# Down projection of eight experts: weight tiles made stationary, the product turned back by transposes

## Chip, core and metric

The kernel runs on one core of a Trainium2 chip. The metric is the device time of one execution in microseconds (us); the profile is one more execution, taken by the hardware profiler. TensorE (PE) multiplies; its weight loads are shown as an engine of their own (PEld), since they run beside the matmuls. VectorE is DVE, ScalarE is ACT, GpSimd is POOL, and SP issues the transfers.

## What is computed

A two-layer decoder trunk for 256 prompt tokens and 8 sample tokens (264 in all), model width 1024. The change lies in the mixture of experts of layer 1: each token goes to two of eight SwiGLU experts of width 1536.

```python
def moe_swiglu(x, router, w_gu, w_dn):
    logits = jnp.einsum('btd,de->bte', x, router).astype(jnp.float32)
    top_v, top_i = lax.top_k(logits, TOP_K)
    top_w = jax.nn.softmax(top_v, axis=-1)
    comb = jnp.einsum('btk,btke->bte', top_w, jax.nn.one_hot(top_i, N_EXPERTS, dtype=jnp.float32)).astype(x.dtype)
    out = jnp.zeros_like(x)
    for e in range(N_EXPERTS):
        out = out + comb[..., e:e + 1] * swiglu(x, w_gu[e], w_dn[e])
    return out
```

`swiglu(x, w_gu, w_dn)` is `(silu(g) * u) @ w_dn`; the change is in this last product.

## The kernel before

Activations lie transposed: partitions are model columns, the free axis is tokens. Every expert has 96 slots (`CAP`); `gather` collects its tokens' columns with a one-hot matrix, and `scatter` adds its product back to `h`. For each expert:

- **Gate and up** (`gate_up`, L848 to L850): 12 units of 1 MB fp32 weights, each split into an fp16 high part by ACT (`hi_gu`, L944) and an fp16 rest by DVE (`lo_gu`, L1271). A unit is 48 matmuls with 128x128 fp16 weights stationary and 96 columns moving.
- **SwiGLU**: ACT takes a tanh of the gate (`gates`, L1201, 128x384 from PSUM), DVE multiplies (`gate`, `hidden_e`), and the result `hid_e` is 12 chunks of 128 x 96, fp32.
- **Down** (`down`, L863): 6 calls with 1 MB of fp32 weights each. Stationary is a chunk of `hid_e` (128 x 96), moving are 512 columns of weights; the product has slots on partitions and fills PSUM banks 2 and 3 of `aux`, one for each half of the model columns. A call is 4 matmuls, and TensorE makes two passes of each fp32 matmul, each with a weight load of its own: 8 passes.
- **Evacuation** at the end of the expert: ACT scales a half by the slots' routing weights into an fp16 high part (L1234), and DVE makes the fp16 rest (`expert_out`, L1788), which signals `ys_ready`.
- **Scatter** (`scatter`, L809 and L810): for each of 8 chunks of model columns two fp16 matmuls of 264 tokens into bank 0 or 1 of `aux`; DVE adds the bank to `h` (`add_scattered`, L1756; for the last expert L1831).

The order of work is written out by hand, for every engine alike: `for e in range(-1, NE)`, and in it `for g in range(6)`. Step g of turn e does two gate/up units of expert e+1 and one down call of expert e. The scatter of expert e-1 lies in steps 0 and 1, the gather of expert e+2 in step 2, its `by_token` transposes in step 3. In the last turn (e = 7) there are no gate/up units left. Banks 0 and 1 of `aux` are handed out in turn, in the order of the table `FILL`: who fills number k waits until k-2 has been emptied (`fill_done`).

Weights are loaded by SP, six slots ahead for gate and up and five for down; a down slot is refilled when `dn_mm` says that its call is done (L382).

Of the kernel before, what the change touches and what calls it, by code (L numbers as in the profile page):

```python
# [77 lines left out]
def aux_fills():  # L78

    order = [("g", 0, i) for i in range(4)] + [("t", 0, 0)]  # L80
    for e in range(-1, NE):
        if e >= 1:
            order += [("s", e - 1, c) for c in range(C)]
        if 1 <= e + 2 < NE:
            order += [("g", e + 2, i) for i in range(4)] + [("t", e + 2, 0)]
    return {key: k for k, key in enumerate(order)}

# [4 lines left out]
def program(nc, a, o):  # L92

    ctx = ExitStack()
    with ctx:
# [97 lines left out]
        sel_t = [gb_flat[:, 2 * D + i * T:2 * D + (i + 1) * T] for i in range(3)]  # L193
        mask_t, cum = var[0:NE, :], rtmp[0:NE, :]
        cmp_a, cmp_b = (x[:, 0:3 * NE * NE].rearrange("p (t m o) -> p t m o", t=3, m=NE) for x in (std, rstd))

# [42 lines left out]
        csl_ready = sem("csl_ready")  # L239
        ys_ready = sem("ys_ready")  # L240
        sp_sel, sp_gat, sp_x, sp_csl = sem("sp_sel"), sem("sp_gat"), sem("sp_x"), sem("sp_csl")
# [263 lines left out]
        def _(pe):  # L505
# [294 lines left out]
            def by_token(e):  # L800
# [3 lines left out]
                last.then_inc(full, 1)  # L804

            def scatter_into(bank, e, c):
                pe.wait_ge(ys_ready, 2 * e + c // 4 + 1)
                rows_to = sel_t[e % 3][0:CAP, :]
                nc.tensor.matmul(bank[:, 0:T], ye[0:CAP, 0, c * P:(c + 1) * P], rows_to, start=True, stop=False)  # L809
                return nc.tensor.matmul(bank[:, 0:T], ye[0:CAP, 1, c * P:(c + 1) * P], rows_to, start=False, stop=True)  # L810
# [42 lines left out]
            def down(i):  # L853

                e, g = i // DN_U, i % DN_U
                pe.wait_ge(d_loaded[i % D_SLOTS], 16 * (i // D_SLOTS + 1))
                pe.wait_ge(hid_e_ready, BLOCKS * e + g // 2 + 1)
                if g == 0 and e:
                    pe.wait_ge(ys_ready, 2 * e)
                w = d_slot[i % D_SLOTS].rearrange("p (c m) -> p c m", c=2)  # L860
                end = g == DN_U - 1
                for half, k in [(h, k) for h in range(2) for k in range(2)] if end else [(h, k) for k in range(2) for h in range(2)]:
                    last = nc.tensor.matmul(aux[0:CAP, 2 + half, :], hid_e[:, 2 * g + k, :],  # L863
                                            w[:, k, half * 512:(half + 1) * 512], start=(2 * g + k == 0),
                                            stop=(2 * g + k == EC - 1))
                    if end and half == 0 and k == 1:
                        last.then_inc(y_half, 1)
                last.then_inc(dn_mm, 1)
# [4 lines left out]
            for e in range(-1, NE):  # L873
                for g in range(DN_U):
                    if e + 1 < NE:
                        gate_up((e + 1) * GU_U + 2 * g)
                        gate_up((e + 1) * GU_U + 2 * g + 1)
                    if e >= 1 and g < 2:
                        scatter(e - 1, (4 * g, 4 * g + 1))
                    if e + 2 < NE and g == 2:  # L880
                        gather(e + 2, 0)
                        gather(e + 2, 1)
                    if e + 2 < NE and g == 3:
                        by_token(e + 2)
                    if e >= 0:
                        down(e * DN_U + g)
                    if e >= 1 and g < 2:
                        scatter(e - 1, (4 * g + 2, 4 * g + 3))
                    if e + 2 < NE and g == 2:
                        gather(e + 2, 2)  # L890
                        gather(e + 2, 3)

            k = FILL["t", NE - 1, 0]
            pe.wait_ge(fill_done[k % 2], k // 2 + 1)
# [21 lines left out]
        def _(act):  # L916
# [278 lines left out]
            def gates(block, half):  # L1195

                act.wait_ge(gu_mm, BLOCK * block + BLOCK)
                if block and block % BLOCKS == 0:
# [3 lines left out]
                                     scale=0.5 * UNSCALE).then_inc(tanh_done, 1)  # L1202

            for g in range(4):
                gathered(0, g)
            by_token(0)
            for e in range(-1, NE):
                for g in range(DN_U):
                    if e + 2 < NE and g == 3:
# [10 lines left out]
                    if e + 2 < NE and g == 2:  # L1220
                        gathered(e + 2, 0)
                        gathered(e + 2, 1)
                    if e + 2 < NE and g == 3:
                        by_token(e + 2)
                    if e == NE - 1 and g in (2, 3, 4):
                        hi(N_PLE[1] + g - 2)
                if e >= 0:
                    act.wait_ge(csl_ready, e + 1)
# [16 lines left out]
        def _(vec_e):  # L1245
# [538 lines left out]
            def expert_out(e, half):  # L1784

                vec_e.wait_ge(yh_ready, 2 * e + half + 1)
                s = slice(half * 512, (half + 1) * 512)
# [7 lines left out]
            for e in range(-1, NE):  # L1795
                for g in range(DN_U):
                    first = (e + 1) * GU_U + 2 * g + SLOTS
                    if g == 0 and 2 <= e + 2 < NE:
                        one_hot(e + 2)
                    if g == 3 and e + 2 < NE:  # L1800
# [3 lines left out]
                    if e >= 1 and g < 2:  # L1804
                        add_scattered(e - 1, 4 * g)
                        add_scattered(e - 1, 4 * g + 1)
                    if first + 1 < GU_ALL:
                        lo_gu(first + 1)
                    if e + 1 < NE:
# [7 lines left out]
                        if g == 5:  # L1817
                            hidden_e(block, 0)
                    if e >= 1 and g < 2:
                        add_scattered(e - 1, 4 * g + 2)  # L1820
                        add_scattered(e - 1, 4 * g + 3)
                    if e == NE - 1 and g in (2, 3, 4):
                        lo(N_PLE[1] + g - 2)
                if e >= 0:
                    expert_out(e, 0)
                    expert_out(e, 1)
                if e + 1 < NE:
                    hidden_e(BLOCKS * (e + 2) - 1, 1)
            for c in range(C):
                vec_e.wait_ge(sc_full, c + 1)  # L1830
# [35 lines left out]
```

## Time and profile before

| | |
|---|---|
| median of 3 runs | 1201.35 us (1200.68 to 1204.06) |
| the profiled execution's own time | 1200.85 us |
| its span, first to last instruction | 1199.2 us |
| PE busy, DVE busy, ACT busy | 97%, 73%, 52% of the span |
| experts' stage | about 749 to 1146 us of the span |
| mean granted TensorE clock | 0.993 |

The span is what the trace covers; 1.65 us of the profiled execution lie outside of it. A busy PE is not PE at its peak: a matmul's record lasts until its results have landed, so that successive records overlap. How fast matmuls follow each other is seen in their starts, or in the chain of work that ended last, which counts each only until the next one starts.

### The profile page before, as it was taken

The page shows a single profiled execution, that of the slowest core. Times are in us where ns is not written, and L with a number is a line of the kernel's source. Part 1 is how long each engine was busy: PE and PEld are TensorE (multiplying, and loading weights), DVE is VectorE, ACT ScalarE, POOL GpSimd, SP SyncE. Part 2 cuts the span into 40 slices and gives each one's busy share as a digit, 9 for nine tenths or more (in the row PEclk, how much of TensorE's full clock was granted, in tenths as well). Part 3 has the DMA queues.
Part 4 walks back from the last instruction along what each step waited for, and adds up shares of the span by engine and source line. Part 5 has one row for each costly group of instructions (what it writes and reads, how often), then busy time and mean ns, then how long its engine had stood idle before and what let it go on. Part 6 is the DMA issues. An engine that isn't in the chain of part 4 may idle for free.

```text
span 1199.2 us, 27341 instructions
## 1 busy us (share of the span) xinstructions
PE 1168.0 (97%) x11977; PEld 933.3 (78%) x11977; DVE 870.7 (73%) x962; ACT 628.7 (52%) x613; POOL 26.7 (2%) x60
## 2 busy tenths in 40 slices
PE   7999999999999999899999997999999999999998
PEld 4888888878888888688888884877777777777456
DVE  5986886877666568994988676777676676767465
ACT  4555744455555446447564436765555555654232
POOL 4000001000000001000001000000000000000000
PEclk8999999999999999999999998999999999999999
DMA  9665665636656554365575555999999999999501
GB/s 268 215 210 178 200 210 190 195 121 211 209 183 202 195 193 147 117 204 184 177 228 193 183 204 188 395 397 408 385 382 377 398 378 377 397 376 330 206 1 37
DMA packets 171067, 289.31 MB, mean 241 GB/s; under 512 B 5195, under 2 KB 132187, under 8 KB 170954
## 3 DMA queue, kind: packets, MB, share of 16 engines
q1 hardware_dynamic: 169242, 283.71, 66.8%
q0 software_dynamic: 1728, 4.16, 1.2%
q8 instruction: 78, 1.28, 0.4%
q14 instruction: 19, 0.16, 0.0%
HBM read 286.53 MB, written 1.52 MB: 240 GB/s over the span
## 4 chain that ended last, share of the span: by engine, by line
PE 89%; DVE 8%; ACT 2%; issue 1%; DMA 0%; ACTq 0%; SPq 0%; DVEq 0%
PE acc L556 16%; PE acc L558 16%; PE acc L557 16%; PE aux L863 14%; PE acc L848 6%; PE acc L850 5%; PE acc L849 5%; PE acc L541 2%; PE acc L548 2%; PE acc L542 2%; PE aux L792 1%; DVE wl L1265 1%; DVE xb L1345 1%; PE aux L645 1%; DVE sa L1293 1%; DVE rstd L1326 1%
## 5 line engine op out<-in xcount | busy, mean ns | idle before, releaser
L556 PE MATMUL acc<-xn,wh 128*128 128x264 f16 x1424 | 393.0, 276 | 2.2 <-DVE wl L1265 2.2
L558 PE MATMUL acc<-xn,wl 128*128 128x264 f16 x1424 | 393.0, 276 | 0.0
L557 PE MATMUL acc<-xn,wh 128*128 128x264 f16 x1424 | 393.0, 276 | 0.0
L1265 DVE SCALAR_TENSOR_TENSOR wl<-raw,wh 128x2048 f16<-128x2048 f32 x124 | 283.5, 2289 | 104.9 <-ACT wh L935 104.3
L935 ACT ACTIVATE wh<-raw 128x2048 f16<-128x2048 f32 x124 | 235.6, 1903 | 0.1
L848 PE MATMUL acc<-ga,wh 128*128 128x96 f16 x1536 | 199.8, 206 | 1.7 <-issue 1.1
L849 PE MATMUL acc<-ga,wh 128*128 128x96 f16 x1536 | 199.7, 206 | 0.0
L850 PE MATMUL acc<-ga,wl 128*128 128x96 f16 x1536 | 199.7, 206 | 0.0
L1271 DVE SCALAR_TENSOR_TENSOR wl<-raw,wh 128x2048 f16<-128x2048 f32 x64 | 144.3, 2287 | 60.6 <-ACT wh L944 60.6
L944 ACT ACTIVATE wh<-raw 128x2048 f16<-128x2048 f32 x64 | 122.1, 1910 | 101.0 <-PE acc L850 97.3
L556 PEld LDWEIGHTS acc<-xn,wh 128*128 128x128 f16 x1424 | 139.3, 98 | 23.4 <-ACT wh L935 2.5
L849 PEld LDWEIGHTS acc<-ga,wh 128*128 128x128 f16 x1536 | 150.4, 98 | 8.5 <-issue 8.3
L848 PEld LDWEIGHTS acc<-ga,wh 128*128 128x128 f16 x1536 | 150.5, 98 | 7.8 <-issue 7.6
L557 PEld LDWEIGHTS acc<-xn,wh 128*128 128x128 f16 x1424 | 139.3, 98 | 21.1
L558 PEld LDWEIGHTS acc<-xn,wl 128*128 128x128 f16 x1424 | 139.3, 98 | 20.9
L850 PEld LDWEIGHTS acc<-ga,wl 128*128 128x128 f16 x1536 | 150.4, 98 | 0.0
L979 ACT ACTIVATE ot<-acc 128x528 f32<-128x528 f32 x47 | 28.6, 609 | 124.3 <-PE acc L558 97.3
L1271 DVE SCALAR_TENSOR_TENSOR wl<-sa,wh 128x2048 f16<-128x2048 f32 x16 | 36.7, 2292 | 32.7 <-ACT wh L944 32.7
L944 ACT ACTIVATE wh<-sa 128x2048 f16<-128x2048 f32 x16 | 30.6, 1911 | 25.8 <-PE acc L850 25.7
L556 PE MATMUL acc<-w,wh 128*128 128x264 f16 x144 | 39.7, 276 | 0.0
L557 PE MATMUL acc<-w,wh 128*128 128x264 f16 x144 | 39.7, 276 | 0.0
L558 PE MATMUL acc<-w,wl 128*128 128x264 f16 x144 | 39.7, 276 | 0.0
(279 smaller groups left out, 1647.8 us busy)
## 6 DMA issues: line engine op xcount, KB each, us to landing
raw<-in_moe_w_gu SPq DMA_DIRECT2D x64, 1024.0 KB, 10.3
raw<-in_w_in SPq DMA_DIRECT2D x56, 1024.0 KB, 5.1
raw<-in_ffn_w_gu SPq DMA_DIRECT2D x24, 1024.0 KB, 5.2
sa<-in_moe_w_gu SPq DMA_DIRECT2D x16, 1024.0 KB, 9.2
xb<-in_moe_w_gu SPq DMA_DIRECT2D x16, 1024.0 KB, 10.7
raw<-in_ffn_w_dn SPq DMA_DIRECT2D x12, 1024.0 KB, 5.2
ya<-in_moe_w_dn SPq DMA_DIRECT2D x10, 1024.0 KB, 7.9
sg<-in_moe_w_dn SPq DMA_DIRECT2D x10, 1024.0 KB, 7.4
```

The lines of the kernel that those rows point to most:

```text
L556: nc.tensor.matmul(bank, hi, x[:, 0, x0 + k, :], start=(k == 0), stop=False)
L557: nc.tensor.matmul(bank, hi, x[:, 1, x0 + k, :], start=False, stop=False)
L558: last = nc.tensor.matmul(bank, lo, x[:, 0, x0 + k, :], start=False, stop=(k == k_chunks - 1))
L848: nc.tensor.matmul(bank, hi, x[:, 0, k, :], start=first, stop=False)
L849: nc.tensor.matmul(bank, hi, x[:, 1, k, :], start=False, stop=False)
L850: last = nc.tensor.matmul(bank, lo, x[:, 0, k, :], start=False, stop=end)
L863: last = nc.tensor.matmul(aux[0:CAP, 2 + half, :], hid_e[:, 2 * g + k, :], w[:, k, half * 512:(half + 1) * 512], start=(2 * g + k == 0), s ...
L935: nc.scalar.activation(wh[:, s, 0:size], raw_slot[s][:, 0:size], ACT.Copy, scale=WS).then_inc(hi_done, 1)
L944: nc.scalar.activation(wh[:, j % SLOTS, :], g_slot[j % G_SLOTS], ACT.Copy, scale=WS).then_inc(g_hi, 1)
L979: nc.scalar.activation(dst, psum_ready(n), func, scale=scale).then_inc(evac_done, 1)
L1265: op(V.scalar_tensor_tensor(out=wl[:, s, 0:size], in0=raw_slot[s][:, 0:size], scalar=WS, in1=wh[:, s, 0:size], op0=ALU.mult, op1=ALU.subtr ...
L1271: op(V.scalar_tensor_tensor(out=wl[:, j % SLOTS, :], in0=g_slot[j % G_SLOTS], scalar=WS, in1=wh[:, j % SLOTS, :], op0=ALU.mult, op1=ALU.su ...
```

## The change

`down` takes 128x128 tiles of the fp32 weights as the stationary operand and moves the 96 columns of `hid_e`; its product then has model columns on partitions and slots on the free axis (4 tiles of 96 columns in each of banks 2 and 3). ACT copies a bank to `y_t` (fp32, in the unused tile `ot`). A new step, `by_slot`, turns it on TensorE, with 4 fp32 transposes for each half, into bank 0 or 1 of `aux`. From there ACT (`slot_rows`) and DVE (`expert_out`) make the two fp16 parts as before. `by_slot` and the evacuation move into step 0 of the next turn, the scatter into steps 1 and 2, the gather into steps 3 and 4. `FILL` gets two fills more for every expert.

```diff
@@ aux_fills
-            order += [("s", e - 1, c) for c in range(C)]
+            order += [("y", e - 1, half) for half in range(2)] + [("s", e - 1, c) for c in range(C)]
...
+    order += [("y", NE - 1, half) for half in range(2)]
@@ TensorE
+            def by_slot(e):
+
+                for half in range(2):
+                    bank, full = fill_bank(("y", e, half))
+                    pe.wait_ge(yt_ready, 2 * e + half + 1)
+                    for c in range(4):
+                        last = nc.tensor.transpose(bank[0:CAP, c * P:(c + 1) * P], y_t[:, 4 * half + c, :], ident[:])
+                    last.then_inc(full, 1)
+
             def scatter_into(bank, e, c):
-                pe.wait_ge(ys_ready, 2 * e + c // 4 + 1)
+                k = FILL["y", e, c // 4]
+                pe.wait_ge(fill_done[k % 2], k // 2 + 1)
@@ down
                 if g == 0 and e:
-                    pe.wait_ge(ys_ready, 2 * e)
+                    pe.wait_ge(yt_ready, 2 * e)
...
-                for half, k in [(h, k) for h in range(2) for k in range(2)] if end else [(h, k) for k in range(2) for h in range(2)]:
-                    last = nc.tensor.matmul(aux[0:CAP, 2 + half, :], hid_e[:, 2 * g + k, :],
-                                            w[:, k, half * 512:(half + 1) * 512], start=(2 * g + k == 0),
-                                            stop=(2 * g + k == EC - 1))
-                    if end and half == 0 and k == 1:
+                for half in range(2):
+                    for k in range(2):
+                        for m in range(4):
+                            at = (4 * half + m) * P
+                            last = nc.tensor.matmul(aux[:, 2 + half, m * CAP:(m + 1) * CAP], w[:, k, at:at + P],
+                                                    hid_e[:, 2 * g + k, :], start=(2 * g + k == 0 and m == 0),
+                                                    stop=(2 * g + k == EC - 1 and m == 3))
+                    if end and half == 0:
                         last.then_inc(y_half, 1)
@@ TensorE, the turns
-                    if e >= 1 and g < 2:
-                        scatter(e - 1, (4 * g, 4 * g + 1))
-                    if e + 2 < NE and g == 2:
+                    if e >= 1 and g == 0:
+                        by_slot(e - 1)
+                    if e >= 1 and g in (1, 2):
+                        scatter(e - 1, (4 * g - 4, 4 * g - 3))
+                    if e + 2 < NE and g == 3:
                         gather(e + 2, 0)
                         gather(e + 2, 1)
-                    if e + 2 < NE and g == 3:
+                    if e + 2 < NE and g == 4:
                         by_token(e + 2)
...
+            by_slot(NE - 1)
@@ ScalarE
+            def slot_rows(e):
+
+                act.wait_ge(csl_ready, e + 1)
+                for half in range(2):
+                    bank, _ = filled(("y", e, half))
+                    nc.scalar.activation(ye[0:CAP, 0, half * 512:(half + 1) * 512], bank[0:CAP, :], ACT.Identity,
+                                         scale=csl[0:CAP, e:e + 1]).then_inc(yh_ready, 1)
+
...
+                    if e >= 1 and g == 0:
+                        slot_rows(e - 1)
...
-                        nc.scalar.activation(ye[0:CAP, 0, half * 512:(half + 1) * 512], aux[0:CAP, 2 + half, :],
-                                             ACT.Identity, scale=csl[0:CAP, e:e + 1]).then_inc(yh_ready, 1)
+                        nc.scalar.activation(y_t[:, 4 * half:4 * half + 4, :].rearrange("p c t -> p (c t)"),
+                                             aux[:, 2 + half, 0:4 * CAP], ACT.Copy).then_inc(yt_ready, 1)
+            slot_rows(NE - 1)
@@ VectorE
-                op(V.scalar_tensor_tensor(out=ye[0:CAP, 1, s], in0=aux[0:CAP, 2 + half, :], scalar=csl[0:CAP, e:e + 1],
-                                          in1=ye[0:CAP, 0, s], op0=ALU.mult, op1=ALU.subtract), ys_ready)
+                op(V.scalar_tensor_tensor(out=ye[0:CAP, 1, s], in0=aux[0:CAP, k % 2, :], scalar=csl[0:CAP, e:e + 1],
+                                          in1=ye[0:CAP, 0, s], op0=ALU.mult, op1=ALU.subtract), fill_done[k % 2])
...
+                    if e >= 1 and g == 0:
+                        expert_out(e - 1, 0)
+                        expert_out(e - 1, 1)
```

The order on TensorE where the last turn begins: the last down call of expert 6, then the first of expert 7 (L863 is `down`, L809 and L810 the scatter of expert 6; shapes are output partitions x moving columns; `x3` counts equal rows). Before:

```order
L863 MATMUL aux<-sg,w 96x512 [waits hid_e_ready,d_loaded1]
L863 MATMUL aux<-sg,w 96x512 x3
L809 MATMUL aux<-gb 128x264 [waits ys_ready,fill_done0]
L810 MATMUL aux<-gb 128x264
L809 MATMUL aux<-gb 128x264 [waits ys_ready,fill_done1]
L810 MATMUL aux<-gb 128x264
L863 MATMUL aux<-xn,w 96x512 [waits ys_ready,hid_e_ready,d_loaded2]
L863 MATMUL aux<-xn,w 96x512 x3
```

And the same place after the change (L878 is `down`, L814 `by_slot`, L821 and L822 the scatter):

```order
L878 MATMUL aux<-w,sg 128x96 [waits hid_e_ready,d_loaded1]
L878 MATMUL aux<-w,sg 128x96 x15
L814 MATMUL aux<-ident,ot 96x128 [waits yt_ready,fill_done0]
L814 MATMUL aux<-ident,ot 96x128 x3
L814 MATMUL aux<-ident,ot 96x128 [waits yt_ready,fill_done1]
L814 MATMUL aux<-ident,ot 96x128 x3
L878 MATMUL aux<-w,xn 128x96 [waits yt_ready,hid_e_ready,d_loaded2]
L878 MATMUL aux<-w,xn 128x96 x15
L821 MATMUL aux<-gb 128x264 [waits fill_done0]
L822 MATMUL aux<-gb 128x264
```

A call has 16 matmuls in place of 4, eight transposes stand where two chunks of the scatter stood, and the scatter has gone behind the next call.

The order on ACT at the end of an expert's turn and the beginning of the next (L944 is the high part of a gate/up unit, L1234 the scaled evacuation, L1201 a tanh). Before:

```order
L944 ACTIVATE wh<-raw 128x2048 [waits gu_mm,g_loaded3]
L1234 ACTIVATE gb<-aux,csl 96x512 [waits y_half,csl_ready]
L1234 ACTIVATE gb<-aux,csl 96x512 [waits dn_mm]
L944 ACTIVATE wh<-sa 128x2048 [waits gu_mm,g_loaded4]
L944 ACTIVATE wh<-xb 128x2048 [waits gu_mm,g_loaded5]
L944 ACTIVATE wh<-raw 128x2048 [waits gu_mm,g_loaded0]
```

After (L962 is the high part, L1261 the copy to `y_t`, L1227 `slot_rows`):

```order
L962 ACTIVATE wh<-raw 128x2048 [waits gu_mm,g_loaded3]
L1261 ACTIVATE ot<-aux 128x384 [waits y_half]
L1261 ACTIVATE ot<-aux 128x384 [waits dn_mm]
L962 ACTIVATE wh<-sa 128x2048 [waits gu_mm,g_loaded4]
L962 ACTIVATE wh<-xb 128x2048 [waits gu_mm,g_loaded5]
L1227 ACTIVATE gb<-aux,csl 96x512 [waits fill_full0,csl_ready]
L1227 ACTIVATE gb<-aux,csl 96x512 [waits fill_full1]
L962 ACTIVATE wh<-raw 128x2048 [waits gu_mm,g_loaded0]
```

Two copies stand in the place of the evacuation, and the evacuation comes behind the two units of step 0.

## Rows read from the trace of the kernel before

**Rows 1.** The page: the chain that ended last, shares of the span by engine.
```profile
PE 89%; DVE 8%; ACT 2%; issue 1%; DMA 0%; ACTq 0%; SPq 0%; DVEq 0%
```
**Rows 2.** A stretch: length; busy PE, PEld, DVE, ACT, POOL; clock; DMA share; GB/s.
```profile
784.00:1121.00 337.00, 337.00 (x4692) 243.68 (x4690) 231.01 (x209) 179.29 (x149) 0.00 (x0) 1.00 0.99 381
```
**Rows 3.** The stretch 784 to 1121: DMA totals, GB/s in 40 slices, and SP's waits.
```profile
GB/s 388 413 406 408 409 408 408 403 374 365 400 380 396 363 388 325 411 389 404 403 389 368 387 378 391 373 357 374 379 409 407 387 364 405 367 379 399 194 370 326
DMA packets 36264, 128.44 MB, mean 381 GB/s; under 512 B 1953, under 2 KB 6049, under 8 KB 36223
...
SPq L382 <- PE aux L863: 261.2, 41, 7.6
```
**Rows 4.** Passes of L863 on PE alone: stretch, length, busy (count), clock, DMA share, GB/s.
```profile
783.00:1146.00 363.00, 173.40 (x384) 1.00 0.94 361
```
**Rows 5.** The chain that ended last, in time order: start, length, work.
```profile
783.69 3.48 PE aux L863 x8
791.25 3.48 PE aux L863 x8
...
831.79 3.44 PE aux L863 x8
...
1131.89 13.75 PE aux L863 x32
...
1155.59 7.12 PE aux L667 x32
```
**Rows 6.** Weight loads by shape: stationary, count, busy us, mean ns (L796 in 784:1121).
```profile
L863 PEld LDWEIGHTS aux<-sg,w 128*96 128x96 f32 x80 | 12.4, 163 | 16.6 <-issue 16.5
...
L667 PEld LDWEIGHTS aux<-pt,side 128*128 128x128 f32 x64 | 12.2, 190 | 2.1
...
L796 PEld LDWEIGHTS aux<-prs,ga 128*96 128x96 f16 x18 | 1.3, 124 | 0.0
```
**Rows 7.** Weight loads in order of time: start, length from first to last.
```profile
804.12 0.21 PEld L796 LDWEIGHTS aux<-prs,ga 128*96 128x96 f16 x3
...
849.00 0.25 PEld L863 LDWEIGHTS aux<-xa,w 128*96 128x96 f32 x2
...
1154.43 0.30 PEld L596 LDWEIGHTS aux<-sa,ones 128*128 128x128 f32 x2 [0.69 <-DVE sa L1293]
```
**Rows 8.** fp32 transposes: weight loads in time, matmuls by shape, and the chain.
```profile
1192.83 1.24 PEld L911 LDWEIGHTS aux<-ident,xb 128*128 128x128 f32 x12 [0.76 <-DVE xb L1345]
...
L911 PE MATMUL aux<-ident,xb 128*128 128x128 f32 x16 | 2.2, 280 | 0.4 <-DVE xb L1345 0.3
...
653.80 0.87 PE aux L653 x8
```
**Rows 9.** Work of DVE and ACT in the experts' stage, by shape.
```profile
L1271 DVE SCALAR_TENSOR_TENSOR wl<-raw,wh 128x2048 f16<-128x2048 f32 x64 | 144.3, 2287 | 60.6 <-ACT wh L944 60.6
L944 ACT ACTIVATE wh<-raw 128x2048 f16<-128x2048 f32 x64 | 122.1, 1910 | 101.0 <-PE acc L850 97.3
...
L1201 ACT ACTIVATE w<-acc 128x384 f32<-128x384 f32 x24 | 10.6, 475 | 0.0
```
**Rows 10.** Where the last turn begins, in order of time.
```profile
1121.21 0.27 PE L809 MATMUL aux<-gb 96*128 96x264 f16 x1
...
1121.26 0.68 ACT L1234 ACTIVATE gb<-aux,csl 96x512 f16<-96x512 f32 x1 [0.97 <-PE aux L863]
...
1122.87 0.64 PE L863 MATMUL aux<-xn,w 128*96 128x512 f32 x1 [1.05 <-DVE gb L1788]
```
**Rows 11.** Behind the last down call, in order of time.
```profile
1145.67 0.68 ACT L1234 ACTIVATE gb<-aux,csl 96x512 f16<-96x512 f32 x1 [0.97 <-PE aux L863]
...
1146.38 0.75 DVE L1788 SCALAR_TENSOR_TENSOR gb<-aux,csl,gb 96x512 f16<-96x512 f32 x1 [0.91 <-ACT gb L1234]
...
1147.05 0.76 DVE L1831 SCALAR_TENSOR_TENSOR h<-acc,h 128x264 f32<-128x264 f32 x2
```
**Rows 12.** The stretch behind it, columns as in rows 2.
```profile
1150.00:1153.00 3.00, 3.00 (x8) 0.91 (x6) 2.92 (x6) 0.00 (x0) 0.00 (x0) 0.57 0.00 0
```

More of the change, by code:

```diff
@@ L194, in program @@
         mask_t, cum = var[0:NE, :], rtmp[0:NE, :]
+        y_t = ot[:].rearrange("p a b t -> p (a b t)")[:, 0:C * CAP].rearrange("p (c t) -> p c t", c=C)
         cmp_a, cmp_b = (x[:, 0:3 * NE * NE].rearrange("p (t m o) -> p t m o", t=3, m=NE) for x in (std, rstd))
@@ L239, in program @@
         csl_ready = sem("csl_ready")
-        ys_ready = sem("ys_ready")
+        yt_ready = sem("yt_ready")
         sp_sel, sp_gat, sp_x, sp_csl = sem("sp_sel"), sem("sp_gat"), sem("sp_x"), sem("sp_csl")
@@ L886, in _ @@
                         down(e * DN_U + g)
-                    if e >= 1 and g < 2:
-                        scatter(e - 1, (4 * g + 2, 4 * g + 3))
-                    if e + 2 < NE and g == 2:
+                    if e >= 1 and g in (1, 2):
+                        scatter(e - 1, (4 * g - 2, 4 * g - 1))
+                    if e + 2 < NE and g == 3:
                         gather(e + 2, 2)
                         gather(e + 2, 3)
+            by_slot(NE - 1)
             k = FILL["t", NE - 1, 0]
@@ L1208, in _ @@
                 for g in range(DN_U):
-                    if e + 2 < NE and g == 3:
+                    if e + 2 < NE and g == 4:
                         gathered(e + 2, 2)
@@ L1219, in _ @@
                         gates(BLOCKS * (e + 1) + 1, 0)
-                    if e + 2 < NE and g == 2:
+                    if e + 2 < NE and g == 3:
                         gathered(e + 2, 0)
                         gathered(e + 2, 1)
-                    if e + 2 < NE and g == 3:
+                    if e + 2 < NE and g == 4:
                         by_token(e + 2)
@@ L1227, in _ @@
                 if e >= 0:
-                    act.wait_ge(csl_ready, e + 1)
                     for half in range(2):
@@ L1786, in expert_out @@
                 vec_e.wait_ge(yh_ready, 2 * e + half + 1)
-                s = slice(half * 512, (half + 1) * 512)
-                op(V.scalar_tensor_tensor(out=ye[0:CAP, 1, s], in0=aux[0:CAP, 2 + half, :], scalar=csl[0:CAP, e:e + 1],
-                                          in1=ye[0:CAP, 0, s], op0=ALU.mult, op1=ALU.subtract), ys_ready)
+                s, k = slice(half * 512, (half + 1) * 512), FILL["y", e, half]
+                op(V.scalar_tensor_tensor(out=ye[0:CAP, 1, s], in0=aux[0:CAP, k % 2, :], scalar=csl[0:CAP, e:e + 1],
+                                          in1=ye[0:CAP, 0, s], op0=ALU.mult, op1=ALU.subtract), fill_done[k % 2])
             one_hot(0)
@@ L1799, in _ @@
                         one_hot(e + 2)
-                    if g == 3 and e + 2 < NE:
+                    if g == 4 and e + 2 < NE:
                         slot_weights(e + 2)
@@ L1803, in _ @@
                         lo_gu(first)
-                    if e >= 1 and g < 2:
-                        add_scattered(e - 1, 4 * g)
-                        add_scattered(e - 1, 4 * g + 1)
+                    if e >= 1 and g in (1, 2):
+                        add_scattered(e - 1, 4 * g - 4)
+                        add_scattered(e - 1, 4 * g - 3)
                     if first + 1 < GU_ALL:
@@ L1818, in _ @@
                             hidden_e(block, 0)
-                    if e >= 1 and g < 2:
-                        add_scattered(e - 1, 4 * g + 2)
-                        add_scattered(e - 1, 4 * g + 3)
+                    if e >= 1 and g == 0:
+                        expert_out(e - 1, 0)
+                        expert_out(e - 1, 1)
+                    if e >= 1 and g in (1, 2):
+                        add_scattered(e - 1, 4 * g - 2)
+                        add_scattered(e - 1, 4 * g - 1)
                     if e == NE - 1 and g in (2, 3, 4):
                         lo(N_PLE[1] + g - 2)
-                if e >= 0:
-                    expert_out(e, 0)
-                    expert_out(e, 1)
                 if e + 1 < NE:
                     hidden_e(BLOCKS * (e + 2) - 1, 1)
+            expert_out(NE - 1, 0)
+            expert_out(NE - 1, 1)
             for c in range(C):
```

## The prediction

> **What bounds the kernel now.** I read the page first. Of the chain that ended last, 89% is TensorE [rows 1]: a microsecond added to TensorE's stream is added to the end. Then the stage that is changed: from 784 to 1121 us TensorE is busy for 337.00 of 337.00 us at the full clock of 2.4 GHz (granted 1.00), while DVE works 231 and ACT 179 us of it [rows 2]. So nothing that TensorE could wait for comes late there. The DMA queues are nearly full as well (share 0.99), but SP spends 261.2 us of the stretch waiting for a down call to free its slot [rows 3]: transfers are asked for as TensorE goes on. So the change is worth what it does to TensorE's own stream, plus what it does at the two places where TensorE has nothing else to do, the start of the last turn and the end.
>
> **What is removed.** 384 passes of fp32 down matmuls [rows 4]. Inside a run of calls a pass takes 13.75 / 32 = 0.430 us from one start to the next [rows 5], in all 384 x 0.430 = 165.0 us. A call behind fp16 work with 96 columns takes 3.48 us and not 3.44 [rows 5], since its first weight load (fp32, 96 columns) is longer than the fp16 pass that covers it: 0.04 us for each of 30 such calls, 1.2 us. Together 166.2.
>
> **What is added to the stream.** 16 matmuls of two passes in each of 48 calls are 1536 passes, each with a weight load of 128 fp32 columns and 96 columns moving. Either of the two can set the pace.
> - Moving: L667 moves 264 fp32 columns in 7.12 / 32 = 0.2225 us, L863 moves 512 in 0.430 [rows 5]. The slope is 0.836 ns a column, and 0.002 us are left over as the hand-over. So 96 columns take 0.082 us.
> - Loading: a load of 96 fp32 columns is 163 ns long, one of 128 is 190 [rows 6]. The 27 ns between them are 0.84 ns a column, so 128 columns occupy 0.108 us, and the other 0.08 us is latency. Where a load can't hide, the next starts as soon as the columns are in: of two loads of 128 columns in 0.30 us the second, 0.19 long, begins 0.11 after the first, and of two of 96 columns in 0.25 us it begins 0.25 - 0.163 = 0.087 after [rows 7].
>
> Does a load wait for the matmul ahead of it? In L863 and L667 it doesn't: passes follow each other at the pace of their columns, with the loads inside. And where the load is the longer one, three loads of L796 (96 fp16 columns, with 2 columns moving) take 0.21 us together [rows 7], where one is 0.12 long [rows 6]: some 0.045 apart, the columns' own time and a little more. I conclude that the longer of the two sets the pace, and that is the load: 0.108 + 0.002 = **0.110 us a pass**. For the range I keep 0.107 (the load's columns with nothing behind them) and 0.115 (0.087 for 96 columns, scaled to 128). Further off lie 0.082 (moving alone) and 0.19 (both, one after the other); they are rivals below.
>
> 1536 x 0.110 = 169.0 us. The first load of a call is exposed by 0.110 - 0.04 behind fp16 passes of 96 columns (two units are 4.08 us of 96 passes, 791.25 - 783.69 - 3.48 [rows 5]), in 24 calls: 1.7 us. The other calls come behind transposes or 264 columns, which cover it. The last pass of a run ends after 0.082, as the fp16 load behind it is short: 46 x 0.028 = 1.3 us back. Together 169.4, against 166.2 removed: **+3.2 us**.
>
> **Transposes.** 8 for each expert. In the end of the kernel the same operation on fp32 (L911) has 12 loads in 1.24 us, and 8 of L653, with 128 columns moving, take 0.87 us of the chain: 0.109 us each [rows 8]. Six experts have theirs in the stream: 48 x 0.109 = **+5.2 us**. The rows say 280 ns for one such matmul, which is its own length; the next starts long before that [rows 8].
>
> The Trainium skill ("TensorE: Matmul & The Clock Gate", Part 4: PE-mode transpose) gives about 275 ns for a 128x128 transpose within a kernel; if that were its cost in a row of transposes, the 48 would take 13.2 us and the sum would be 8 us higher. The trace has that figure as the length of one and 0.109 as the distance; I take the distance.
>
> **Start of the last turn.** Before, TensorE goes through two chunks of the scatter (four passes of 0.11, 0.45 us) and then waits for ACT and DVE until the banks are free: 1121.21 to 1122.87, 1.66 us [rows 10]. After, the first half is transposed at once (0.44), and the second once ACT has copied its 384 columns. ACT began on that half at 1121.26; a copy of this shape takes 0.475 [rows 9], so the transposes run from about 1121.8 to 1122.25, and down goes on. With the 0.45 of scatter, which now comes later, that is 1.5 us: **-0.2**.
>
> **End of the last down call.** Before, ACT starts on the second half at 1145.67, DVE on its second part 0.71 later, and the additions to `h` begin 0.67 after that [rows 11]. After, ACT first copies (0.47), while the first half's transposes go on; then it scales the first half, to 1.15, and the second, to 1.83, whose transposes ended near 1.2. So DVE's second part starts at about 1.86 and not at 0.71, and the additions behind it are as much later: **+1.2 us**.
>
> **Costed at nothing, and what covers it.** In turns 1 to 6 `by_slot` comes behind two units, 4.08 us after the down call; the copies it waits for take two times 0.475 [rows 9]. The scatter waits for DVE's two parts. Queued ahead of them are one high part on ACT (1.91) and one rest on DVE (2.29) [rows 9], then 0.75 for each part: some 5.7 us behind the second unit. TensorE reaches the scatter after transposes, a call and two more units, 0.87 + 3.5 + 4.08 = 8.4 us. If this cover were gone, all behind it on TensorE would wait, a few us an expert. The gather moves one step back, and its product is due a step and a half after that, over 10 us. ACT gets 0.95 us more for each expert and DVE nothing; both have over 100 us to spare in the stretch [rows 2].
>
> Sum: 3.2 + 5.2 - 0.2 + 1.2 = **+9.4 us**. The profiled execution would go from 1200.85 to 1210.3; the median of the runs shown is 0.5 above it, so I expect 1201.35 + 9.4, some **1211 us**.
>
> **The rivals.**
> - *Moving columns alone set the pace* (the other side). If the loads of a row of such passes can overlap each other, a pass takes 0.082: 1536 x 0.082 = 126.0, 43.4 us less than counted, 34 us below the time before. Then transfers would hold it: 128.44 MB of this stretch at the highest rate of a slice, 413 GB/s, are 311 us in place of 337 [rows 3], so 26 us at most: 1175. It decides once a pass falls under 0.104. For it: every pass in this trace that is much repeated goes at its columns' pace. Against it: the loads of L596 and L863 with nothing to hide behind [rows 7], and L796. Chance 5%.
> - The Trainium skill (same page, Back-to-back issue gap) has a formula that counts moving columns alone, and says itself that it counts too little at small sizes, where the load has no room in it; by it this rival would hold. No pass in the trace with a load longer than its columns goes that fast.
> - *Loads are not hidden at all* in a row of short fp32 passes: 0.19 each, 1536 x 0.08 = 123 us more, 1334. Only L863 and L667 speak against it, which are all longer. Chance 3%.
> - *TensorE's clock falls* in the calls. In a call the columns move for only 0.082 of 0.110. In the trace the granted clock is 1.00 throughout the stretch, and falls to 0.57 between 1150 and 1153, behind the waits at the end of the stage [rows 11, 12]. At 1.2 GHz for all of the calls: 170 us more; for a tenth of them, 1228. Chance 4%.
> - *The steps do not mesh*: DVE has the additions of steps 1 and 2 beside the products of the gates, and TensorE waits for banks. At 1 to 2 us for each of six experts, 1217 to 1223. Chance 7%.
> - *No change that can be seen*: passes at 0.105 and the end covered by the low clock that is there anyway [rows 12]; within 3.6 us. Chance 6%.
>
> **How the numbers follow.** The likeliest case has 75%: 1211, from 1206 (0.107 a pass, -4.6) to 1220 (0.115, +7.7, and up to 1.7 more if the low clock of [rows 12] lasts into L667). The steps' rival lies half within. With an edge towards the sixth rival, 1205 to 1220 is the range for 8 in 10. About 0.3% (3.6 us) is what a measurement of this kernel can tell from no change. Faster: 5%. Same: 7%, the sixth rival and the likeliest's lower edge. Slower: 88%.
>
> **What would show it.** In the profile after: 1536 passes of down, 0.110 apart, with loads 0.19 long that touch each other (PEld's idle time by "issue" in down, 16.5 for 80 loads now [rows 6], gone); transposes 0.109 apart; TensorE without a wait in the stretch, which is some 8 us longer; DVE's last part at the end 1.86 us after ACT's first copy of that half. I am wrong if passes of down are under 0.104 or over 0.12 apart, if the granted clock falls within the stage, or if TensorE waits for `fill_done` in turns 1 to 6.

## Time and profile after: the result

The changed kernel takes **1215.09 us** (median of 4 executions, 1214.56 to 1217.94), the kernel before, run beside it, 1202.13 (1200.68 to 1204.06). The ratio, estimated from the executions and not from the two medians, is **1.0116, with an interval of 1.0104 to 1.0128**: slower, by 13.0 us where +9.4 was forecast. The profiled execution took 1214.67 us, with a span of 1213.0; that of before had 1200.85 and 1199.2, so the two spans are 13.8 us apart.

The page of the changed kernel, its chain that ended last by engine and by line:

```profile
PE 89%; DVE 7%; ACT 2%; issue 1%; DMA 0%; ACTq 0%; SPq 0%; DVEq 0%
PE acc L558 15%; PE acc L560 15%; PE acc L559 15%; PE aux L878 14%; PE acc L860 5%; PE acc L861 5%; PE acc L862 5%; PE acc L543 2%; PE acc L544 2%; PE acc L550 2%; PE aux L794 1%; DVE wl L1293 1%; DVE xb L1373 1%; PE aux L647 1%; DVE rstd L1354 1%
```

TensorE carries the same share of the chain as in [rows 1], and down (now L878) is 14% of it. Next the stretch 784 to 1121 of the changed kernel, with the columns of [rows 2], and behind it the low clock at the end of the stage:

```profile
784.00:1121.00 337.00, 337.00 (x5603) 335.65 (x5600) 230.07 (x207) 184.85 (x161) 0.00 (x0) 1.00 0.97 370
...
1163.00:1167.00 4.00, 4.00 (x13) 1.49 (x12) 3.86 (x9) 0.00 (x0) 0.00 (x0) 0.57 0.00 0
```

What has changed is PEld: weight loads were in progress for 243.68 of the 337 us [rows 2], and now are for 335.65. ACT has 5.6 us more and DVE no more, and the granted clock is 1.00 (2.4 GHz) throughout. The place to judge this change was TensorE's weight loads. The Trainium skill says that too ("Perfetto Trace Analysis", Identifying the Most-Contended Engine): how near TensorE is to its limit is to be read from the arithmetic done against its peak and from the busy share of weight loads, not from the busy share of matmuls. Here the matmuls' share is 100% before and after, and the loads' goes from 72% to 99.6%.

Shapes in the same stretch of the changed kernel (count, busy us, mean ns | idle before); tile `xn` is one of the five that hold down weights, and the other four read alike:

```profile
L878 PE MATMUL aux<-w,xn 128*128 128x96 f32 x256 | 29.9, 275 | 0.0
L878 PEld LDWEIGHTS aux<-w,xn 128*128 128x128 f32 x256 | 29.2, 192 | 0.0
L814 PE MATMUL aux<-ident,ot 128*96 128x128 f32 x48 | 6.3, 273 | 0.0
```

The loads of down, which stood idle for 16.6 us around 80 loads before [rows 6], no longer stand idle at all. How fast the passes follow each other is to be seen in the chain that ended last, in order of time (start, length, work), where rows with a count are unbroken runs:

```profile
785.30 3.61 PE aux L878 x32
...
833.77 0.88 PE aux L814 x8
834.65 3.55 PE aux L878 x32
...
1133.20 0.50 ACT ot L1261
1133.70 0.14 issue
1133.84 0.61 PE aux L814 x4
...
1147.48 10.71 PE aux L878 x96
1158.21 0.50 ACT ot L1261
1158.71 0.14 issue
1158.85 0.63 PE aux L814 x4
```

A run of 96 passes takes 10.71 us: 0.1116 for one. A call of 32 passes takes 3.61 us behind two units and 3.55 behind transposes or scatter, where one of 8 passes took 3.48 and 3.44 [rows 5]. Eight transposes take 0.88, that is 0.110 each, where [rows 8] had 0.109. Behind the last call ACT's copies, which did not exist before, lie on the chain.

The difference of 13.8 us, put together from the starts of TensorE's work in both traces:

| where | forecast, us | measured, us |
|---|---|---|
| 48 down calls (166.4 before, 171.8 now) | +3.2 | +5.4 (0.113 a call) |
| 48 transposes of six experts | +5.2 | +5.3 |
| start of the last turn | -0.2 | +0.1 |
| end of the last call to the end of the kernel | +1.2 | +1.4 (53.55 to 54.98) |
| first gather to first down call (39.47 to 40.60) | 0 | +1.1 |
| ahead of the first gather (744.06 to 744.54), unchanged code | 0 | +0.5 |
| sum | +9.4 | +13.8 |

From the first down call to the end of the last, the stage grew from 362.09 to 372.88 us, +10.8, which is the sum of the first three rows.

### The profile page after: what moved, and what is told of

It is laid out like the page before. It is cut to its first block, busy times and chain, and to the rows that moved or that the text cites. A ratio compares the mean times of both kernels' runs of the same rounds, so it can differ in the third digit from the quotient of the medians.

```text
span 1213.0 us, 29805 instructions
## 1 busy us (share of the span) xinstructions
PE 1181.0 (97%) x13193; PEld 1051.4 (87%) x13193; DVE 871.1 (72%) x962; ACT 636.1 (52%) x629; POOL 26.8 (2%) x60
## 4 chain that ended last, share of the span: by engine, by line
PE 89%; DVE 7%; ACT 2%; issue 1%; DMA 0%; ACTq 0%; SPq 0%; DVEq 0%
PE acc L558 15%; PE acc L560 15%; PE acc L559 15%; PE aux L878 14%; PE acc L860 5%; PE acc L861 5%; PE acc L862 5%; PE acc L543 2%; PE acc L544 2%; PE acc L550 2%; PE aux L794 1%; DVE wl L1293 1%; DVE xb L1373 1%; PE aux L647 1%; DVE rstd L1354 1%
## 5 line engine op out<-in xcount | busy, mean ns | idle before, releaser
L962 ACT ACTIVATE wh<-raw 128x2048 f16<-128x2048 f32 x64 | 122.3, 1911 | 88.0 <-PE acc L862 84.3
L962 ACT ACTIVATE wh<-sa 128x2048 f16<-128x2048 f32 x16 | 30.6, 1912 | 43.7 <-PE acc L862 43.4
## 6 DMA issues: line engine op xcount, KB each, us to landing
xb<-in_moe_w_gu SPq DMA_DIRECT2D x16, 1024.0 KB, 10.8
```

The source lines that it names most:

```text
L962: nc.scalar.activation(wh[:, j % SLOTS, :], g_slot[j % G_SLOTS], ACT.Copy, scale=WS).then_inc(g_hi, 1)
```

## Experiments

Two theories stood against each other for the main term. **Mine**: of an fp32 pass, the longer of weight load (0.84 ns a column) and moving columns (0.84 ns a column) sets the pace, so 128 loaded columns give 0.11 whatever moves. **The rival**: the columns that move set it, with something fixed per pass added. Then: do transposes cost 0.109 us in a row; and what lies behind the 1.1 us that no term had?

**1. move128: 128 columns moving in place of 96.** Four chunks of `hid_e` lie side by side, so a window of 128 columns can move through the same weights.

```diff
-                            last = nc.tensor.matmul(aux[:, 2 + half, m * CAP:(m + 1) * CAP], w[:, k, at:at + P],
-                                                    hid_e[:, 2 * g + k, :], ...
+                            first = min((2 * g + k) % 4 * CAP, 4 * CAP - P)
+                            block4 = hid_e[:, (2 * g + k) // 4 * 4:..., :].rearrange("p c t -> p (c t)")
+                            last = nc.tensor.matmul(aux[:, 2 + half, m * P:(m + 1) * P], w[:, k, at:at + P],
+                                                    block4[:, first:first + P], ...
```

> The changed kernel, with 128 columns moving in each pass of the down calls in place of 96 (32 columns of the neighbouring chunk go along, so the sums of the slots are no longer those of the reference). My theory: the load of 128 fp32 columns sets the pace, and 128 columns moving take 0.109 us, still less than the 0.1115 that a pass takes now; passes stay 0.111 to 0.113 apart and the time stays within 2 us of the changed kernel's 1215 us. Rival: a short fp32 pass costs its moving columns and a fixed 0.03 us on top (0.082 + 0.03); then passes are 0.139 apart and the time is 42 us longer, 1257 us.

Measured: 1216.98 us against 1201.97 of before (ratio 1.0123, 1.0106 to 1.014; the interval overlaps that of the change). The chain in order of time:

```profile
786.82 3.64 PE aux L880 x32
...
1150.21 10.73 PE aux L880 x96
```

A third more columns, and 96 passes take 10.73 us and not 10.71. The moving columns do not set the pace. They are not quite free either, with as many moving as are loaded: a call behind two units takes 3.64 us in place of 3.61, and the stage 374.10 us in place of 372.88.

**2. load96: 96 of the 128 weight columns are loaded.** All weights are still transferred.

```diff
-                            last = nc.tensor.matmul(aux[:, 2 + half, m * CAP:(m + 1) * CAP], w[:, k, at:at + P],
+                            last = nc.tensor.matmul(aux[0:CAP, 2 + half, m * CAP:(m + 1) * CAP], w[:, k, at:at + CAP],
```

> The changed kernel, with 96 of the 128 columns of each weight tile loaded in the down calls, so that 32 of every 128 model columns of the product are left out. My theory: the load has 96 columns, 0.080 us and some 0.004 behind it, about 0.085 us a pass; 1536 x 0.027 = 41 us less of TensorE's work in the calls, and what the transfers don't hold back of it is less time, at least 25 us, under 1190 us. Rival (moving columns plus a fixed part): nothing changes in the moving columns, so passes stay 0.111 apart and the time stays at 1215 us.

Measured: 1177.52 us in one execution, 37.6 less than the changed kernel. The chain, the loads by shape in 784 to 1121, that stretch as in [rows 2], and its waits of SP and TensorE (us in total, times, longest):

```profile
1112.87 8.17 PE aux L878 x96
```
```profile
L878 PEld LDWEIGHTS aux<-w,xn 128*96 128x96 f32 x320 | 28.2, 165 | 0.7 <-issue 0.6
```
```profile
784.00:1121.00 337.00, 334.54 (x5999) 330.75 (x5997) 242.66 (x222) 193.01 (x169) 0.00 (x0) 1.00 0.99 388
```
```profile
SPq L384 <- PE aux L878: 181.8, 42, 7.4
...
PE aux L821 <- DVE h L1784: 1.7, 4, 0.7
PE aux L878 <- issue: 0.5, 1, 0.5
PE aux L814 <- ACT ot L1261: 0.2, 1, 0.2
```

8.17 us for 96 passes are 0.0851 each: the pace follows the loaded columns (0.1116 - 0.0851 = 0.0265 for 32 columns, 0.83 ns each). Together with move128 that separates the theories: same moving columns and fewer loaded, faster; same loaded and more moving, the same. 1536 x 0.0265 = 40.7 us were to be gained; the stage shrank from 372.88 to 335.64, by 37.2, and new short waits of the scatter on DVE's additions show where some of the rest went. The prediction had put a floor of the transfers at 26 us below the time before [rows 3]. The stage of load96 is 26.4 us shorter than that of before, so it has come that far; but TensorE waited for no transfer in it, and SP still waited 181.8 us for down calls to free their slots. What held it there is TensorE's own work, and not that floor. I had set the highest rate of a slice against the bytes of 337 us, while the stage is 363 us long [rows 4]: 363 x 361 GB/s are 131 MB, 317 us at 413 GB/s, so by that reckoning the floor lies some 45 us below.

**3. move48: 48 columns moving**, under loads of 128.

```diff
-aux[:, 2 + half, m * CAP:(m + 1) * CAP] ... hid_e[:, 2 * g + k, :]
+aux[:, 2 + half, m * CAP:m * CAP + CAP // 2] ... hid_e[:, 2 * g + k, 0:CAP // 2]
```

> The changed kernel, with 48 columns moving in each pass of the down calls in place of 96, so that the product of the slots 48 to 95 is left out. My theory: the load sets the pace, passes stay 0.111 to 0.112 apart, and the time stays within 3 us of 1215 us. Rival (moving columns plus a fixed part): 0.042 + 0.03 = 0.072 us a pass, 60 us less of TensorE's work, and a time below 1190 us.

Measured: 1236.2 us in one execution. The chain; stretches with columns as in [rows 2], and then stretches for L878 alone (length, busy PE and PEld, clock, DMA share, GB/s):

```profile
835.89 3.51 PE aux L878 x32
```
```profile
784.00:847.00 63.00, 63.00 (x1058) 62.95 (x1054) 44.60 (x37) 37.25 (x32) 0.00 (x0) 1.00 1.01 395
847.30:850.70 3.40, 3.40 (x39) 3.13 (x39) 2.96 (x5) 0.00 (x0) 0.00 (x0) 0.50 1.00 367
```
```profile
844.10:847.30 3.20, 3.20 (x30) 3.20 (x29) 0.99 1.01 407
847.30:850.70 3.40, 0.17 (x2) 0.01 (x1) 0.50 1.00 367
1157.90:1188.60 30.70, 20.61 (x97) 20.61 (x96) 0.50 0.00 1
```

At the full clock my theory holds: 3.51 us a call with half the columns, as against 3.55. But its time was wrong by 21 us. Seven stretches of 3.4 us in the stage, and one of 30.7 us from the last calls on, show a granted clock of 0.50 (1.2 GHz); in the long one a pass takes 20.61 / 97 = 0.212 us. Half of seven times 3.4 is 11.9 us, 97 passes times 0.101 are 9.8; less 48 calls that are 0.04 us shorter, that is 19.8, and the stage is 19.4 us longer (372.88 to 392.32).

Each of the eight begins as a down call ends: the 3.2 us ahead of 847.3 are full of passes of L878, 30 of them, and the piece behind has two. So in the seven it is the fp16 work behind a call that runs at half the clock, and only in the last turn, where calls follow each other, the calls themselves. That is near to "TensorE's clock falls in the calls", one of the prediction's rivals: it comes about with 48 columns moving, and is not seen with 96 or 128, where the stage is at 1.00 in every profile. This is a single execution, and the kernel before, too, has had one at a mean clock of 0.851 (1357.26 us); so it is the place of the eight falls, and not the time, that speaks for the 48 columns as their cause.

**4. twice_t: each transpose twice**, so that the stream has 48 more.

```diff
-                    for c in range(4):
+                    for c in (0, 1, 2, 3, 0, 1, 2, 3):
```

> The changed kernel, with each of the eight transposes of an expert made twice into the same place. My theory: they lie on TensorE's path at 0.109 us each; 48 more in turns 1 to 6 are 5.2 us, and the last turn and the end have 4 to 8 more each, 0.4 to 1.3 us together: 1221 us, 5.5 to 7 us over the changed kernel. First rival: they stand in time that TensorE would have waited anyway, and the time stays at 1215 us. Second rival: a transpose costs its whole length of about 0.275 us; then 13 us or more, 1229 us.

Measured: 1222.66 us, ratio 1.0177 (1.016 to 1.0194), some 7.6 above the changed kernel. The stage grew by 5.7 us (372.88 to 378.58): 5.2 in the six experts and 0.5 where the last turn begins. The chain:

```profile
834.63 1.75 PE aux L814 x16
```

16 in 1.75 us, 0.109 each, also in the longer row: as costed, and far from their length of 273 ns. Behind the last call the end is 0.5 us longer (54.98 to 55.44), for the eight more that lie on its path. These 6.2 us are what was expected; the rest of the 7.0 by which the span grew lies ahead of the first down call, where nothing was edited.

**5. steps_alone: the kernel before, with the changed kernel's order of steps** (scatter in steps 1 and 2, gather in 3, `by_token` in 4) and nothing else.

```diff
-                    if e >= 1 and g < 2:
-                        scatter(e - 1, (4 * g, 4 * g + 1))
-                    if e + 2 < NE and g == 2:
+                    if e >= 1 and g in (1, 2):
+                        scatter(e - 1, (4 * g - 4, 4 * g - 3))
+                    if e + 2 < NE and g == 3:
...
-                    if e + 2 < NE and g == 3:
+                    if e + 2 < NE and g == 4:
...
```

> The kernel before, with only the moves in the order of work: the scatter in steps 1 and 2, the gather in steps 3 and 4; down, evacuation and the scatter's waits as before. My theory: the later gather costs 1.1 us before the first down call, since the wait for the gather's banks (2.0 us) no longer falls together with a wait of TensorE for its own instructions (0.8 us), which then comes by itself; the rest of the moves costs nothing. So 1.1 us over the kernel before, 1203.1 us, and the first down call some 784.7 us after the start in place of 783.5. Rival: the moves cost nothing, and the 1.6 us by which the first down call came later in the changed kernel were of one execution.

Measured: 1203.45 us against 1202.23, ratio 1.001 (1.0001 to 1.002), some 1.2 us. From first gather to first down 40.66 us, where before has 39.47 and the changed kernel 40.60. TensorE's waits in the first turn (e = -1, gates and ups of expert 0, no down), before:

```profile
PE aux L792 <- ACT ga L1185: 1.4, 1, 1.4
PE acc L848 <- issue: 0.7, 1, 0.7
PE acc L848 <- ACT wh L944: 0.6, 1, 0.6
```

The changed kernel:

```profile
PE aux L794 <- ACT ga L1203: 1.8, 1, 1.8
PE acc L860 <- issue: 0.8, 1, 0.8
PE acc L860 <- ACT wh L962: 0.6, 1, 0.6
PE acc L861 <- issue: 0.6, 1, 0.6
```

In each, the first row is the second half of the gather, waiting for ACT to empty its banks. A down call lies between the halves in the later turns and nothing in the first, so the wait is there in either order. Moved back a step, it is 0.4 us longer, and there is one more short wait "by issue", with 0.1 more in the other: together the 1.1 us.

The trace of steps_alone agrees with that only in part. The gather's wait is 1.8 us there too. But the waits "by issue" of the whole turn are 2.7 us, where before has 1.1, and its clock rose sooner (a mean of 0.96 between first gather and first down, 0.93 in the other two): that it comes to nearly the 40.60 us of the changed kernel is in part chance. And its stage is 0.8 us longer than that of before (362.09 to 362.93), 0.45 of it where the last turn begins: the scatter that stood ahead of the wait for the evacuation comes later, and the wait is 1.6 us in place of 1.0:

```profile
PE aux L863 <- DVE gb L1788: 1.6, 1, 1.6
```

So the 1.2 us of this run are not those of the first turn alone. What it shows is that the moved steps, which I had costed at nothing, carry about a microsecond where the weights' orientation has no part in it.

**6 to 8. first_gather, first_gather_again and change_again**: the changed kernel with the gather of the first turn alone put back to steps 2 and 3, twice, and the changed kernel once more.

```diff
-                    if e + 2 < NE and g == 3:
+                    if e + 2 < NE and g == 2 + (e >= 0):
...
-                    if e + 2 < NE and g == 4:
+                    if e + 2 < NE and g == 3 + (e >= 0):
```

> The changed kernel, with the gather and the by-token transposes of expert 1 (turn -1 alone) back in steps 2 and 3. My theory: the wait for instructions falls together with the wait for the gather again, and the kernel is 1.1 us faster than the changed one, 1214 us, 12 us over the kernel before. Rival: no difference, 1215 us, 13 us over the kernel before.

> The changed kernel with the gather of expert 1 back in steps 2 and 3 once more. My theory: 0.8 to 1.1 us under the changed kernel of this call, with three waits of TensorE in turn -1 where the changed kernel has four. Rival: the wait for instructions moves and is no shorter; within 0.3 us of the changed kernel.

> The changed kernel once more, as it is, beside the next one on the same chip: 1215 us, 13 us over the kernel before; about 40.6 us from the first gather to the first down call.

Measured: 1214.28 us (ratio 1.0099, 1.0084 to 1.0114), then 1216.12 (1.0121, 1.0105 to 1.0137) beside 1216.13 for the changed kernel (1.0118, 1.0102 to 1.0134). Waits in the first turn, first_gather and first_gather_again:

```profile
PE acc L860 <- issue: 3.8, 3, 1.9
PE aux L794 <- ACT ga L1203: 1.4, 1, 1.4
```
```profile
PE aux L794 <- ACT ga L1203: 1.4, 1, 1.4
PE acc L860 <- issue: 1.1, 2, 0.7
PE acc L860 <- ACT wh L962: 0.9, 1, 0.9
```

The gather's wait is back at 1.4 in both, so its 0.4 us do come from the step. But the waits "by issue" go from 1.1 to 3.8 us between two profiles of the same code, more than what is looked for. The first run came out 0.8 us under the changed kernel, where 1.1 was expected; its repetition, expected at 0.8 to 1.1 under, was level with it, as its rival had it. The times do not resolve it.

The traces do better, when all of them are taken. From first gather to first down call the profiles with the early gather took 39.47 (before), 39.47 (last_turn below), 39.73 and 40.60 us; those with the late one 40.60 (the changed kernel), 40.66 (steps_alone), 40.75 to 40.88 (move128, load96, move48 and twice_t, whose first turn is that of the changed kernel) and 41.64 (change_again). Each side has one that stands out by a microsecond. The early 40.60 is first_gather, with its 3.8 us of waits "by issue". The late 41.64 is change_again, where the clock fell once within the turn, as in no other profile (columns as in [rows 2]):

```profile
773.50:776.90 3.40, 3.40 (x48) 3.40 (x46) 2.47 (x4) 0.58 (x3) 0.00 (x0) 0.50 1.04 414
```

Without these two the late gather costs 0.9 to 1.4 us; with them a microsecond in the mean.

**9 and 10. two_waits and last_turn**: can the kernel before be made faster at the two places that this study showed to wait? In last_turn the last expert's down goes into banks of `acc`, free by then, so that it need not wait for the banks of expert 6's product. In two_waits that is done too, and in the first turn the second half of the gather comes a step later.

```diff
-                if g == 0 and e:
+                if g == 0 and 0 < e < NE - 1:
...
-                    last = nc.tensor.matmul(aux[0:CAP, 2 + half, :], hid_e[:, 2 * g + k, :],
+                    last = nc.tensor.matmul((acc if e == NE - 1 else aux)[0:CAP, half if e == NE - 1 else 2 + half, :], hid_e[:, 2 * g + k, :],
...
```

> The kernel before, without two of its waits: the down calls of expert 7 write into banks of acc that are free by then, so that they need not wait for the evacuation of expert 6 (1.2 us), and in turn -1 the second half of the gather and the by-token transposes come a step later, so that TensorE has work while ACT empties the banks (1.6 us, of which 0.8 may come back as a wait for instructions). Expected: 1.5 to 2.5 us under the kernel before, about 1200 us. Rival: additions to h hold the last turn, and waits move only; within 1 us of the kernel before.

> The kernel before, with only the first of the two waits taken away: the down calls of expert 7 write into banks 0 and 1 of acc, and the last scatter uses the four banks of acc in the order 2, 3, 0, 1, so that the end loses nothing for want of a bank. My theory: the 1.2 us of waiting at the start of the last turn are gone and the end is as long as before (53.5 us behind the last down call, where the version with three banks had 54.4): 1.2 us under the kernel before, 1201.0 us. Rival: the end gives it back again; within 0.3 us of the kernel before.

Measured: two_waits 1201.08 against 1202.23 (0.999, 0.9981 to 0.9999), last_turn 1200.87 against 1201.87 (0.9994, 0.9985 to 1.0003): 1.2 and 1.0 us under, where 1.5 to 2.5 and 1.2 were expected. TensorE at the start of the last turn in last_turn, in order of time:

```profile
1122.49 0.28 PE L810 MATMUL aux<-gb 96*128 96x264 f16 x1
1122.60 2.31 PE L863 MATMUL acc<-xn,w 128*96 128x512 f32 x5
```

The wait of [rows 10] is gone, and the stage is 1.25 us shorter (360.84) in the trace; the interval includes no change. In two_waits the gather's wait is gone as well (first row before), and four others have come, so that this turn gained nothing (39.76 us against 39.47):

```profile
PE acc L848 <- issue: 1.9, 2, 1.3
PE acc L849 <- issue: 0.7, 1, 0.7
PE acc L848 <- ACT wh L944: 0.6, 1, 0.6
PE acc L850 <- issue: 0.6, 1, 0.6
```

## Why the prediction was right

Its likeliest case is what happened: slower, for the reasons given, inside the range. The spans are 13.8 us apart where +9.4 was forecast. Of the 4.4 us between them 2.2 are the hand-over of the passes, 1.6 lie ahead of the first down call, where nothing had been costed, and 0.6 are in the transposes and the two terms of the last turn.

- **What bounds.** Right: no new wait of TensorE between 784 and 1121, and SP's waits for down calls are still there, 268.3 us for 261.2 [rows 3].
- **The pass is set by its load.** Shown by move128 and load96. The step that was mis-sized is the hand-over: I took 0.002 us per pass from passes whose columns are the longer part. With the load as the longer part, 0.1116 - 0.108 leaves nearly 0.004. Over 1536 passes that is +2.4 us: the calls take 171.8 us, not 169.4. What they replaced took 166.4 and not 166.2, so +3.2 became +5.4. The Trainium skill ("TensorE: Matmul & The Clock Gate", LDWEIGHTS) counts a load by its columns, P / 1.2 ns: as an estimate 107 ns for 128 and 80 for 96. For these fp32 weights the paces 0.1116 and 0.0851 agree, with some 5 ns on top. Moving columns alone, at the 0.082 us that the prediction took from its rows for 96 columns, would have been some 30 ns short.
- **Transposes.** Right, +5.3 for +5.2; twice_t repeats the distance of 0.109.
- **Start of the last turn.** Almost: TensorE waits 0.23 us for ACT's copy in place of 1.05 for DVE, has two times four transposes on top, and the scatter that comes later takes its 0.45. The second four began 0.84 us after the first, where I had let them begin 0.6 after: +0.1, not -0.2.
- **End.** Right in mechanism: ACT copies first, and all behind it is later. The rows of the changed kernel in order of time:

```profile
1158.21 0.49 ACT L1261 ACTIVATE ot<-aux 128x384 f32<-128x384 f32 x1 [1.29 <-PE aux L878]
1158.71 1.47 ACT L1227 ACTIVATE gb<-aux,csl 96x512 f16<-96x512 f32 x2
...
1159.43 1.54 DVE L1816 SCALAR_TENSOR_TENSOR gb<-aux,csl,gb 96x512 f16<-96x512 f32 x2 [4.76 <-ACT gb L1227]
```

  DVE's second part starts halfway through the last row, near 1160.2, 2.0 us behind ACT's copy, where I had 1.86. The low clock behind it is as before (a mean of 0.57 in the 4 us from 1163, and in the 4 us from 1149 before) and has no part in the difference.
- **Costed at nothing.** The scatter and `by_slot` are covered, as argued: in turns 1 to 6 TensorE waits for no `fill_done`. The gather's step back is not free in the first turn. I had counted what its product is needed for, and not what its second half waits for itself.
- **The rivals.** *Moving columns alone*: falls with move128 and load96, and its 1175 us rested on a transfer floor that load96 did not meet. *Loads not hidden*, 0.19 a pass: falls, passes are 0.112 apart. *Clock*: 1.00 in the stage; among these profiles only that of move48 has it lower there. *Steps do not mesh*: no bank wait in the stretch. *No visible change*: falls with the interval.

What stays open: how much of the 1.1 us in the first turn belongs to the change. The traces give nearly all of it to the later gather, but the waits "by issue", a part of it, differ between executions by more, and the times do not tell.

## What to carry to other kernels

For an fp32 matmul with many weight tiles, count both sides of every pass, columns loaded and columns moved, at 0.84 ns each here: the longer sets the pace. Swapping the operands so that the large matrix is loaded instead of moved leaves its columns where they were, each read once at the same price, and adds four times the hand-overs and whatever turns the result back; it can pay only where that leaves fewer columns to load than there were to move. A step that is moved "for free" should be checked in the turn that lacks the work which usually separates its halves.

## What the hardware showed that was not expected

- With 48 columns moving under loads of 128, the granted clock fell to 0.50 in pieces of 3.4 us amid an unbroken stream of matmuls, each behind a down call, and for 30.7 us from the last calls on; in the stages with 96 and 128 moving it did not. The profile shows TensorE busy for 3.40 of 3.40 us in such a piece, so its busy time did not tell.
- A DMA share of 0.97 was not a bound: load96 transferred the same weights at a share of 0.99 and 388 GB/s in place of 370, its stage was 37 us shorter, and TensorE waited for none of them.
- In the first turn TensorE stops now and then for nothing that the profile shows, 0.6 to 1.9 us at a time. A 16 KB packet on a queue of its own, named instruction, starts some 2.4 us before each of these stops ends; one is in the stretch 752.2 to 754.2 of the changed kernel (packets, MB, share), with a stop that ends at 755.6:

```profile
q8 instruction: 1, 0.02, 3.2%
```

  They come about every 6.1 us while gate and up matmuls are 42 ns apart. In the stretch 784 to 1121 of the same trace 44 such packets come and TensorE does not stop once, so a packet alone makes no stop. That the waits are for instructions is inferred from this, and was not tried.
